# Next tile's B and C columns inside the down-projection, dealt output additions, and another order in the prefix

### What is the reference?

```python
h = rmsnorm(x, mix_pre_norm)
u = h @ w_in                      # [ssd z | ssd x,B,C | ssd dt | lru gate | lru x | merge gates]
y_a = ssd_mixer(...)              # causal conv4 + silu on x,B,C; chunked scan; SiLU(z)-gated RMSNorm
y_b = rglru_mixer(...)            # GeLU gate * RG-LRU(conv4(lru x))
merged = g_a * (y_a @ w_proj_ssm) + g_b * (y_b @ w_proj_lru)
x = x + rmsnorm(merged @ w_out, mix_post_norm)
h = rmsnorm(x, ffn_pre_norm)
f_gate, f_val = split(causal_dwconv(h @ w_ffn_up, ffn_conv_w) + ffn_conv_b)
f = (gelu(f_gate) * f_val) @ w_ffn_down
x = x + rmsnorm(f, ffn_post_norm)
```

### Which lines change?

Prefix and last tile: the transposes of the next tile's second row chunk (`norm_T(1, nx, 1, 6)`) go ahead of the lx pair that they followed, and in the prefix the fourth lx pair goes ahead of the fifth xb pair. Own tiles: the next tile's two xb pairs of B and C are computed on TensorE between the second and third weight block of the down-projection's second half, and their evictions and convolutions go ahead of that half's; the time-step matmuls and decays move some row chunks earlier. The four output additions (`down_out`) leave the end of the down-projection and stand each behind one of the other four convolutions of the next tile; their four inverse roots become one, and the store is issued four weight loads later. The PSUM pairs of the six xb pairs change.

```diff
@@ xb_pr @@
-        return 3 - i % 2 if ti < F0 else i % 2 if ti == F0 else i % 4
+        return 3 - i % 2 if ti < F0 else i % 2 if ti == F0 else (1, 0, 3, 2, 0, 1)[i]
@@ pe prefix_tile and last_tile @@
             B_T(ti, 7)
+            norm_T(1, nx, 1, 6)
             lx_ahead(ti, 0)
-            norm_T(1, nx, 1, 6)
             ri(ti, 2)
@@ pe prefix_tile @@
             decays(nx, 2)
+            lx_ahead(ti, 3)
             xb_kept(nx, 4)
             ri(nx, 0)
-            lx_ahead(ti, 3)
             xb_kept(nx, 5)
@@ pe own_tile @@
-            for h in (1,) if ti == F0 else (2, 0, 1):
+            for h in (1,) if ti == F0 else (0, 1):
...
+                            if kb == 1 and i == 0:
+                                dt_in(ti + 1, 0)
                             if kb == 1 and i == 3:
-                                dt_in(ti + 1, 0)
-                            if kb == 2 and i == 2:
                                 decays(ti + 1, 1)
                     tally.same(("w_free", k), ("dn", ti, h, kb, j))
+                    if (h, kb) == (1, 1) and ti + 1 < NT:
+                        k, w = weights(ti + 1, "xb", 2)
+                        xb_pair(ti + 1, 0, w)
+                        xb_pair(ti + 1, 1, w)
+                        tally.same(("w_free", k), ("xb", ti + 1, 10))
@@ act own_tile @@
-            for i in range(4 if i_f == 0 else 0, 6):
+            if i_f > 0:
+                xb_out(ti, 0)
+            for i in range(4 if i_f == 0 else 2, 6):
...
-                    if h == 1:
+                    if h == 1 and ti + 1 == NT:
                         act.wait_ge(*on("dn_s", ti, j))
                         rstd(S_D + j, R_DN + j, 1, C_EPS, "a_ffn", "dn_r", ti, j)
                 if h == 0 and ti + 1 < NT:
                     dt_out(ti + 1)
                     decays_out(ti + 1)
+                    xb_in(ti + 1, 0)
+                    xb_in(ti + 1, 1)
+            if ti + 1 < NT:
+                act.wait_ge(*on("dn_s", ti, DOWN_J[-1]))
+                rstd(S_D, R_DN, NJ, C_EPS, "a_ffn", "dn_r", ti, DOWN_J[-1])
...
@@ dve own_tile @@
-            for i in range(4 if ti == F0 else 0, 6):
+            for i in range(4 if ti == F0 else 2, 6):
                 xb_conv(ti, i)
+                if ti > F0:
+                    down_out(ti - 1, DOWN_J[i - 2])
...
                 decays(ti + 1)
+                xb_conv(ti + 1, 0)
+                xb_conv(ti + 1, 1)
             for i, j in enumerate(DOWN_J):
...
-                if i > 0:
+                if i > 0 and ti + 1 == NT:
                     down_out(ti, DOWN_J[i - 1])
-            down_out(ti, DOWN_J[-1])
+            if ti + 1 == NT:
+                down_out(ti, DOWN_J[-1])
@@ sp_program @@
-            if n == 4 and ti > F0:
+            if n == 8 and ti > F0:
                 store(ti - 1)
```

More of the change, by code:

```diff
@@ L1320, in own_tile @@
                     decays_out(ti + 1)
+                    xb_in(ti + 1, 0)
[3 more added lines that the diff above has]
+                rstd(S_D, R_DN, NJ, C_EPS, "a_ffn", "dn_r", ti, DOWN_J[-1])
+                for j in DOWN_J[:-1]:
+                    tally.same(("dn_r", ti, j), ("dn_r", ti, DOWN_J[-1]))
         junk_by = [("ready",)]
```

### What did one profiled run look like?

One profiled execution on the slowest core, in us unless ns is written; L12 is line 12 of the kernel. 1 busy time (PEld: TensorE's weight loads), 2 busy tenths in 40 slices (PEclk: granted clock), 3 DMA queues, 4 the chain that ended last, 5 costly groups with the idle time before them and its releaser, 6 DMA issues.

```text
span 1727.9 us, 26900 instructions; the slowest of 8 cores (1723.9 to 1727.9 us)
## 1 busy us (share of the span) xinstructions
PE 1457.5 (84%) x8830; PEld 757.3 (44%) x8830; DVE 1303.4 (75%) x2014; ACT 1114.1 (64%) x2097; POOL 122.8 (7%) x198
## 2 busy tenths in 40 slices
PE   3667666647988979998898999988989998898997
PEld 1333333323444567644445544444554444445443
DVE  2778787978697578658976893899569668975982
ACT  3788888885799165536973652699266437964651
POOL 5021212010001000000010000000100000000000
PEclk9878787878999999999999999999999999999999
DMA  9999999999322524551235244421524551234342
GB/s 210 140 229 126 124 125 124 150 149 155 77 99 98 171 98 160 182 195 50 99 111 207 101 187 176 171 99 74 186 107 171 195 191 39 110 135 161 147 147 97
DMA packets 80525, 240.72 MB, mean 139 GB/s; under 512 B 5506, under 2 KB 51970, under 8 KB 60292
## 3 DMA queue, kind: packets, MB, share of 16 engines
q1 hardware_dynamic: 32548, 200.17, 33.1%
q0 software_dynamic: 47840, 38.83, 21.3%
HBM read 264.19 MB, written 47.19 MB: 180 GB/s over the span
## 4 chain that ended last, share of the span: by engine, by line
PE 53%; ACT 16%; issue 15%; DVE 14%; DMA 2%; DVEq 0%; ACTq 0%; POOL 0%; POOLq 0%
PE ps_pair L362 18%; PE ps_pair L710 15%; PE ps_pair L853 8%; ACT s_gen L882 5%; DVE s_gen L1357 4%; PE ps_pair L707 3%; PE ps_pair L446 3%; DMA s_slot<-w_in 2%; ACT s_junk L882 2%; DVE s_gen L1354 2%; ACT L882 2%; DVE s_ssm_state L1354 2%; DVE s_ybuf L1354 2%; PE ps_pair L562 1%; DVE s_x_tok L1357 1%
## 5 line engine op out<-in xcount | busy, mean ns | idle before, releaser
L1357 DVE SCALAR_TENSOR_TENSOR s_gen<-ps_pair,s_cvec,s_gen 128x511 f32<-128x511 f32 (+3 forms) x684 | 462.0, 740 | 63.1 <-ACT s_edge L882 61.1
L362 PE MATMUL ps_pair<-s_hT,s_slot 128*128 128x512 bf16 (+1 forms) x1664 | 379.2, 385 | 23.1 <-ACT s_gen L882 8.9
L882 ACT ACTIVATE s_gen<-ps_pair,s_cvec 128x512 f32<-128x512 f32 x292 | 210.6, 773 | 135.5 <-PE ps_pair L710 71.7
L710 PE MATMUL ps_pair<-s_hT,s_slot 128*128 128x512 bf16 (+1 forms) x1296 | 258.7, 362 | 12.4 <-ACT s_hT L882 12.4
L362 PEld LDWEIGHTS ps_pair<-s_hT,s_slot 128*128 128x128 bf16 x1664 | 160.8, 100 | 227.6 <-issue 53.4
L710 PEld LDWEIGHTS ps_pair<-s_hT,s_slot 128*128 128x128 bf16 x1296 | 128.7, 100 | 139.9 <-issue 13.2
L853 PE MATMUL ps_pair<-s_slot,s_regA 128*128 128x512 bf16 x768 | 169.8, 379 | 6.2 <-DVE s_gen L1357 4.8
L882 ACT ACT_TABLE_LOAD x95 | 121.9, 1283 | 43.1 <-DVE s_gen L1357 11.6
L882 ACT ACTIVATE s_junk<-ps_pair 128x512 bf16<-128x512 f32 (+2 forms) x49 | 36.2, 739 | 168.9 <-PE ps_pair L562 89.5
L362 PE MATMUL ps_pair<-s_regB,s_slot 128*128 128x512 bf16 (+2 forms) x576 | 128.5, 375 | 10.9 <-DVE s_ybuf L1357 6.2
L882 ACT ACTIVATE s_gen<-s_gen,s_cst 128x512 f32<-128x512 f32 x192 | 136.2, 776 | 0.3
(11 more groups left out here) (206 smaller groups left out, 2052.2 us busy)
## 6 DMA issues: line engine op xcount, KB each, us to landing
s_slot<-wscr SPq DMA_DIRECT2D x150, 1024.0 KB, 6.3
s_x_tok<-x SPq DMA_DIRECT2D x36, 512.0 KB, 9.3
wscr<-w_up POOLq DMA_DIRECT2D x12, 1024.0 KB, 105.1
out<-s_x_tok SPq DMA_DIRECT2D x16, 512.0 KB, 3.0
wscr<-w_down POOLq DMA_DIRECT2D x6, 1024.0 KB, 124.4
s_gen<-x SPq DMA_DIRECT2D x12, 512.0 KB, 6.9
s_slot<-w_in POOLq DMA_DIRECT2D x4, 1024.0 KB, 39.9
wscr<-w_in POOLq DMA_DIRECT2D x4, 1024.0 KB, 65.3
```

The lines of the kernel that those rows point to most:

```text
L362: mm = pe.do.matmul(out, w[:, kc, co:co + 128], act_T[:, kc, cs], start=(kc == 0), stop=(kc == 7))
L710: mm = pe.do.matmul(pair[pr][:, k, ts], w[:, kc, co:co + 128], hT[:, kc, ts], start=(kc == 0), stop=(kc == 7))
L882: return act.do.activation(out=out, in_=in_, func=func, **kw)
L1357: return dve.do.scalar_tensor_tensor(out=out, in0=a, scalar=s, in1=b, op0=op0, op1=op1)
```

### How fast was the old version?

| | |
|---|---|
| time, median of 3 | 1730.4 us (1730.26 to 1731.38) |
| the profiled execution | 1729.46 us, span 1727.9 us on the slowest core |
| busy, TensorE / VectorE / ScalarE | 84% / 75% / 64% of the span |
| busy share of the 16 DMA engines, in tenths | 9 in the first nine fortieths of the span, then 2 to 5 |
| granted clock of TensorE, in tenths | 7 to 9 in the first ten fortieths, 9 after |

### What happened to the run time?

New time over old: 0.9891, so faster.

The changed kernel takes 1712.3 us (1710.3 to 1712.7): 0.9891 of before, 95% interval 0.9872 to 0.9911, or 18.9 us less. The profiled execution took 1712.6 us, its span is 1711.0 us, 16.9 us less than that of before. By the two profiled executions, as means of the eight cores, 11.9 us are saved when the first own tile begins (by the start of its time-step sums), and 5.6 us more up to the end: from sums to sums the next three own tiles are 2.5, 2.4 and 0.7 us shorter.

A forecast was written before the change was run, and what follows sets the result against it. No engine was full in the prefix: TensorE, ScalarE and VectorE wait for each other in turn. Terms of 13, 6 and 2 us sum to 21 us, 1709 us; a fifth held back gives 1713 us, with 1739 us as the slower case.

The forecast's parts named there:

- the transposes put first in the prefix: Prefix: transposes ahead of the lx pair fall into TensorE's idle time; 3.2 us for each of four tiles, 13 us.
- the lx pair (two blocks of the recurrent branch) moved ahead there: Prefix: lx pair ahead of the fifth xb pair; about 2 us in each of three tiles, 6 us.
- the own tiles: Between own tiles, two of six xb pairs move into the down-projection: about 0.7 us at each of three boundaries, 2 us.
- 4 us held back: A fifth of the 21 us sum, held back for handovers that reappear, taking the forecast from 1709 to 1713 us.
- the head of ScalarE's queue in the prefix: Prefix: the copy of the transposes heads ScalarE's list; it idles 3.98 us while cast, SiLU pairs and gates could have gone.
- The forecast's other reason: Prefix: put first, the transposes fall into TensorE's idle time, of which 8.43 us stood ahead of the lx pair.
- idle time filled is time saved: Prefix: the lx pair fills TensorE's idle 4.14 us and removes ScalarE's 2.30 us wait for the sixth xb pair; 6 us.
- the boundaries between own tiles: Own tiles: VectorE has 3.66 us of slack behind its convolutions, so TensorE's order decides; about 0.7 us per boundary.
- The way to be slower: VectorE's own list paces the prefix and returns the gain; each own-tile boundary loses 3 us to delayed evictions: 1739 us.

### Why was the prediction right, and which of its terms were not?

**The total.** 1713 us was forecast and 1712.3 us measured, but three terms were off and their errors cancelled. Forecast were 13 us for the transposes put first in the prefix, 6 us for the lx pair (two blocks of the recurrent branch) moved ahead there and 2 us for the own tiles, less 4 us held back, so 17 us. Alone, the first measured 14.4 us less, the second 3.5 us more and the third 5.2 us less, 16.1 us in sum; together they gave 18.9 us, with an interval of some 3 us to either side. The larger part of the gain has the cause that was forecast; that the total came within 2 us of the forecast gain is luck.

**The main cause: the head of ScalarE's queue in the prefix.** The forecast said that ScalarE idled 3.98 us for a copy of transposes while the cast, the SiLU pairs and the gates behind it could have gone. That is what the runs show. With the transposes ahead of the lx pair as the only change the kernel was 14.4 us faster (10.9 to 17.7 us by its interval), and with TensorE's order untouched but ScalarE's copy moved behind the ready work it was 14.0 us faster (10.9 to 17.0 us). In both, the way from the transposes of B to the next gate function fell from 21.3 to 17.3 us in the third prefix tile. The forecast's 3.2 us a tile, 13 us, was a little small: with the transposes moved alone the four tiles became 3.0 to 4.1 us shorter (means of the eight cores). That the lx pair behind the transposes would start later was right, by 1.7 us and not 1 us in the third tile. The forecast's other reason, that the transposes fall into TensorE's idle time, is not what counted: in the second run they don't, and the gain is the same. On ScalarE the Trainium skill, "TensorE: Matmul & The Clock Gate", section "Architectural detail: the array is 16× 32×32, not 1× 128×128", says in passing that ScalarE and VectorE take their queues strictly in order; the trace agrees, with 3.98 us of idle time ahead of work that, in the run with only ScalarE's order changed, went without a wait.

**The step that failed: idle time filled is time saved.** The lx pair ahead of the fifth of the six pairs of x, B and C ("xb") was to fill 4.14 us of TensorE's idle time and take away ScalarE's wait of 2.30 us for the sixth pair, 6 us over three tiles. Alone it made the kernel 3.5 us slower (1.7 to 5.4 us). In the third prefix tile the fifth pair's wait fell to 0.65 us, but the sixth pair needs a bank that VectorE frees one convolution later, and VectorE's list had not become shorter: TensorE then stood 4.01 us ahead of the sixth pair. That pair began at a granted clock of 0.50, that is 1.2 GHz, and took 5.22 us; before, it had followed the lx pair directly at 1.00, 2.4 GHz, where a pair takes 3.5 us. The Trainium skill, "TensorE: Matmul & The Clock Gate", section "Part 1: The HAM clock gate (the "warmup" mystery)", says that the engine's clock is throttled by default and that activity releases it; the trace agrees, with 0.50 behind the wait of 4.01 us and 1.00 without one. ScalarE's wait for the sixth pair was 2.66 us instead of 2.30, and the time from one tile's transposes of B to the next tile's stayed as it was, 85.3 us up to the third tile and 91.8 us from it on: nothing was won.

The loss came at the handover from the third prefix tile to the last tile. The forecast had multiplied the rows of one tile by three, and here they did not hold: TensorE had waited only 2.01 us ahead of the fifth pair and 0.57 us ahead of the sixth, which took 3.61 us, and ScalarE 0.99 us for it. With the lx pair moved, TensorE waited 2.73 us ahead of the sixth pair, which took 5.30 us, and ScalarE waited 2.68 us. The last tile's first lx pair then started 1.6 us later behind that tile's transposes of B and took 6.38 us instead of 5.52 us. From the last tile's transposes of B to those of the first own tile it was 3.1 us longer on each of four cores, near the 3.5 us of the times. How much of this is the lower clock, and how much the longer wait, was not measured apart. The 4 us that the forecast held back for handovers that reappear cover less than half of the 9.5 us by which this term was off alone.

**The term that was too small: the boundaries between own tiles.** Here two of the next tile's six xb pairs moved into the down-projection. The forecast said that TensorE would wait some 2 us for a bank and VectorE some 4 us for the third pair, and measured are 1.36 and 4.18 us where the third own tile begins. It gave 0.7 us to each of three boundaries, 2 us, by TensorE's order, VectorE having 3.66 us of slack at the time-step sums. The part alone gave 5.2 us (2.8 to 7.4 us). The forecast had not counted that TensorE stood 3.19 us in the middle of the z matmuls (the gate columns of the state part), for ScalarE, which still evicted the xb pairs, and that the z matmuls behind that wait took 4.98 us for sixteen instead of 3.5 us. With two convolutions done ahead, both are gone: TensorE's waits and slow matmuls came to 3.40 + 1.45 us before and to 2.64 us after, and the sums follow the start of the down-projection 1.8 to 2.3 us sooner (means of the eight cores at the three boundaries). Dealing the additions between the convolutions is not the gain: put back at the end of the down-projection, with the rest of the own-tile part kept, the kernel was 6.7 us faster than before (4.3 to 9.3 us).

**The way to be slower did not come.** It was that VectorE's list paces the prefix and returns the gain, while each boundary between own tiles loses 3 us. Its first half describes the lx move, alone; the boundaries gained 1.8 to 2.3 us each.

### What carries over to other kernels?

When an engine waits at the head of its list, ask what stands behind it and is ready, and move either that work ahead or the awaited work up on the other engine: here the two gave the same 14 us. Idle time in front of one instruction is not time to be won by putting other work there, unless the engine that releases the next instruction also comes earlier: follow its list first. Before a term is multiplied by the number of tiles, read the rows of each of them. Count a wait on TensorE together with the matmuls behind it, which may run at half the clock.

### What was not expected of the hardware?

The length of the wait just ahead does not tell the clock behind it. In the own tile TensorE stood 1.36 us ahead of the four xb pairs and ran them at a granted clock of 1.00; before the change it stood 3.19 us within the z matmuls, and the stretch behind had a mean of 0.55, most of it at the lower level; busy times by stretch (start and end, length, busy time of each engine, granted clock, DMA share, GB/s), after and before:

```profile
1073.30:1087.00 13.70, 13.70 (x64) 6.07 (x64) 9.45 (x19) 9.66 (x18) 0.00 (x0) 1.00 0.42 154
```

```profile
1107.90:1111.00 3.10, 3.10 (x9) 1.09 (x10) 3.07 (x8) 1.58 (x3) 0.00 (x0) 0.55 0.00 0
```

So the wait of 3.19 us cost about 1.45 us more (4.98 less 3.53 us) than its own length, and two waits of 1.36 and 1.28 us cost no more than theirs. But in the third prefix tile of the changed kernel a wait of 0.48 us stands ahead of sixteen matmuls that took 6.37 us:

```profile
279.52 6.37 PE L362 MATMUL ps_pair<-s_regB,s_slot 128*128 128x512 bf16 x16 [0.48 <-DVE s_dtv L1368]
```

```profile
279.50:285.70 6.20, 6.17 (x16) 2.24 (x17) 5.25 (x10) 1.91 (x5) 0.61 (x4) 0.55 1.11 110
```

In the 10 us or so ahead of it TensorE had also waited 2.84 and 2.44 us, with little work between. In the own tile, TensorE had worked for 14 us without a wait ahead of the 1.36 us.
